# A conditioned two-layer decoder trunk: six instead of four weight pieces held by row tile at the hand-over between stages

## What was changed

Leaving chunks of eight pieces now hold six pieces by row tile, not four; the four-piece one still holds four. The two transposing units come after the third and fourth held piece, no longer after the third and last of four. In the arriving chunk that follows an eight-piece one, the table load, the squares and the root of row tile 0 (ScalarE) and the merge, the partial sum, the reciprocal and the scaling (VectorE) stand ahead of the split of piece 0; the first two units of row splits on both engines come ahead of piece 3, where the first came ahead of piece 2. The merge now precedes the partial sum in all arrivals. In the last MLP one modulation load of the chunk behind the arriving one moves from piece 1 to piece 6.

```diff
+HOLD_LONG = 6
-ADA_GATE_B = after((1, 3, 5, 7), (0, 2, 4, 6), (0, 2, 4, 6))
+ADA_GATE_B = after((3, 5, 6, 7), (0, 2, 4, 6), (0, 2, 4, 6))
...
             def gemm_leave(par, pairs, hi, lo, side=None, units=True):
                 claim_main(par)
-                for j in range(pairs - HOLD):
+                hold = HOLD_LONG if pairs == PIECES else HOLD
+                for j in range(pairs - hold):
...
-                for j in range(pairs - HOLD, pairs):
+                for j in range(pairs - hold, pairs):
                     held.append((j, next_piece()))
                     last = piece(par, pairs, hi, lo, *held[-1], (0,))
                 last.then_inc(tile_done, 1)
                 for j, s in held:
                     piece(par, pairs, hi, lo, j, s, (1,)).then_inc(mm_done, 1)
-                    if units and j == pairs - 2:
+                    if units and j == (pairs - 4 if hold == HOLD_LONG else pairs - 2):
                         unit(0)
-                if units:
-                    unit(1)
+                    if units and j == (pairs - 3 if hold == HOLD_LONG else pairs - 1):
+                        unit(1)
...
-            def arrive(before, sections):
+            def arrive(before, sections, long=True):       # ScalarE
                 units = [high_unit(u, sections) for u in range(2 * T)]
-                side = {2: [load_sqrt, *before, tile_root(0), units[0]], 3: [units[1], tile_root(1)], 4: units[2:4]}
+                early = [load_sqrt, *before, tile_root(0)]
+                side = {0: early if long else [], 2: [*([] if long else early), *units[0:0 if long else 1]],
+                        3: [*units[0 if long else 1:2], tile_root(1)], 4: units[2:4]}
...
-            def arrive(keep=False, soon=False):
+            def arrive(keep=False, long=True):             # VectorE
...
-                early = [sum_part, leave(0), tile_recip(0), stage_unit(0)]
-                if soon:
-                    early = [leave(0), sum_part, tile_recip(0), stage_unit(0)]
-                side = {0: early if soon else [],
-                        2: [*([] if soon else early), units[0], leave(1, 2), *kept[0]],
-                        3: [units[1], tile_recip(1), stage_unit(2), *kept[1], counted],
+                early = [leave(0), sum_part, tile_recip(0), stage_unit(0)]
+                if long:
+                    side = {0: early, 3: [units[0], leave(1, 3), *kept[0]]}
+                else:
+                    side = {0: early, 2: [units[0], leave(1, 2), *kept[0]], 3: []}
+                side = {**side, 3: [*side[3], units[1], tile_recip(1), stage_unit(2), *kept[1], counted],
                         4: [units[2], *kept[2], units[3], *kept[3]]}
```

More of the change, by code:

```diff
@@ L1125, in mlp @@
             def mlp(final, sections):
-                chunk(PIECES, arrive([squares_of(2)], sections))
+                chunk(PIECES, arrive([squares_of(2)], sections, final))
                 def relu_rows():
@@ L1664, in mlp @@
             def mlp(ada, first_ada):
-                chunk(0, PIECES, arrive(soon=bool(ada)))
+                chunk(0, PIECES, arrive(long=not ada))
                 def mid_rows():
```

## The computation

```
h = modulate(rms_norm(x, norm_g[layer, 0]), shift_t, scale_t)
y = mixer_a(...) if layer < N_A_LAYERS else mixer_b(...)      # attention, ends in "@ w_o"
x = x + gate_t[:, None, :] * y
h = modulate(rms_norm(x, norm_g[layer, 1]), shift_m, scale_m)
x = x + gate_m[:, None, :] * sq_relu_mlp(h, mlp_w1[layer], mlp_w2[layer])

def rms_norm(t, gain):
    y = t32 * lax.rsqrt(jnp.mean(t32 * t32, axis=-1, keepdims=True) + NORM_EPS)
    return (y * gain.astype(jnp.float32)).astype(t.dtype)
def sq_relu_mlp(h, w1, w2):
    return jnp.square(jax.nn.relu(h @ w1)) @ w2
```

## Where the time went without the edit

| | |
|---|---|
| median of 3 runs | 2406.0 us (2403.98 to 2406.04) |
| profiled execution | 2406.45 us, span 2404.6 us, mean granted clock 0.996 |
| PE (TensorE matmuls) busy | 2344.9 us, 98% |
| DVE (VectorE) busy | 1800.7 us, 75% |
| ACT (ScalarE) busy | 1261.2 us, 52% |
| weight pieces, DMA | x800, 512 KB, 4.3 us from issue to landing |
| weight split, ACT and DVE | 1058 and 1223 ns each |
| HBM | 276 GB/s over the span |

### Its profile

The page is one execution under the profiler, slowest core; times in us unless marked ns, Lnnn a source line. Parts: engine busy times, 40 slices in busy tenths (PEclk is TensorE's granted clock), DMA queues, the critical chain, the costliest instruction groups (busy, mean ns, idle before and its releaser), DMA issues.

```text
span 2404.6 us, 28885 instructions
## 1 busy us (share of the span) xinstructions
PE 2344.9 (98%) x11297; PEld 1932.3 (80%) x11297; DVE 1800.7 (75%) x2344; ACT 1261.2 (52%) x2145; POOL 51.5 (2%) x82
## 2 busy tenths in 40 slices
PE   6899999999999999999999999999999999999999
PEld 3368888887888888888887878878788888888887
DVE  6777887878999878888797888769875555555554
ACT  3166566467544544634546676654753553553543
POOL 3000000001000000000001000000100000000000
PEclk8999999999999999999999999999999999999999
DMA  9977987956999888888795987747785556555555
GB/s 391 424 289 272 353 301 283 339 182 247 378 378 353 328 300 336 302 326 334 285 367 203 331 301 261 274 169 289 296 293 193 190 186 194 190 187 193 189 188 172
DMA packets 150999, 665.36 MB, mean 277 GB/s; under 512 B 17392, under 2 KB 17872, under 8 KB 121424
## 3 DMA queue, kind: packets, MB, share of 16 engines
q1 hardware_dynamic: 150864, 663.53, 75.6%
HBM read 661.33 MB, written 2.13 MB: 276 GB/s over the span
## 4 chain that ended last, share of the span: by engine, by line
PE 79%; DVE 8%; DMA 7%; ACT 5%; issue 1%; SPq 0%; ACTq 0%; DVEq 0%
PE main L492 18%; PE main L404 14%; PE main L406 14%; PE main L405 14%; PE main L493 9%; DMA qT<-ada 4%; DVE w_lo L1221 3%; DVE ada_raw L1228 2%; DMA ada_raw<-ada 2%; DMA w_raw<-w 2%; PE main L418 2%; PE main L420 2%; PE main L419 2%; ACT w_hi L829 1%; DVE qT L1228 1%
## 5 line engine op out<-in xcount | busy, mean ns | idle before, releaser
L829 ACT ACTIVATE w_hi<-w_raw 128x1024 fp32r<-128x1024 f32 x776 | 816.1, 1058 | 817.2 <-DMA w_raw<-w 812.6
L1221 DVE TENSOR_TENSOR w_lo<-w_raw,w_hi 128x1024 fp32r<-128x1024 f32 x776 | 940.4, 1223 | 386.0 <-ACT w_hi L829 379.5
L492 PE MATMUL main<-hT,w_hi 128*128 128x512 f32 x1856 | 654.6, 398 | 0.0
L1228 DVE CUSTOM_DVE_ANT_0 ada_raw<-ada_raw,c_row,biasc 128x2048 f32<-128x2048 f32 x208 | 492.2, 2366 | 51.7 <-DMA ada_raw<-ada 50.1
L493 PE MATMUL main<-hT,w_lo 128*128 128x256 f32 x1856 | 520.2, 280 | 0.0
L492 PEld LDWEIGHTS main<-hT,w_hi 128*128 128x128 f32 x1856 | 348.6, 188 | 86.0
L404 PE MATMUL main<-w_hi,mid_hi 128*128 128x512 f32 x960 | 373.9, 389 | 0.3 <-DVE w_lo L1221 0.3
L405 PE MATMUL main<-w_lo,mid_hi 128*128 128x512 f32 x960 | 373.5, 389 | 0.0
L406 PE MATMUL main<-w_hi,mid_lo 128*128 128x512 f32 x960 | 373.5, 389 | 0.0
L404 PE MATMUL main<-w_hi,hT 128*128 128x512 f32 x880 | 353.8, 402 | 0.6 <-ACTq L873 0.6
L493 PEld LDWEIGHTS main<-hT,w_lo 128*128 128x128 f32 x1856 | 350.3, 189 | 0.3
(11 more groups left out here) (225 smaller groups left out, 1749.0 us busy)
## 6 DMA issues: line engine op xcount, KB each, us to landing
w_raw<-w SPq DMA_DIRECT2D x800, 512.0 KB, 4.3
ada_raw<-ada SPq DMA_DIRECT2D x208, 1024.0 KB, 7.1
qT<-ada SPq DMA_DIRECT2D x16, 1024.0 KB, 11.1
gate<-gate_rows SPq DMA_DIRECT2D x4, 1024.0 KB, 7.8
xs<-x SPq DMA_DIRECT2D x1, 2048.0 KB, 7.8
out<-xs SPq DMA_DIRECT2D x3, 512.0 KB, 6.7
out<-xs SPq DMA_DIRECT2D x2, 256.0 KB, 2.5
st_a<-lamb SPq DMA_DIRECT2D x1, 256.0 KB, 19.5
```

The source lines that it names most:

```text
L492: pe.matmul(banks[f][:, :], w_hi[:, s, wc], hT[:, :, kt, :], start=(kt == 0), stop=False)
L829: act.activation(w_hi[:, s, :], w_raw[:, s, :], ACT.Copy).then_inc(hi_done, 1)
L1221: dve.tensor_tensor(w_lo[:, s, :], w_raw[:, s, :], w_hi[:, s, :].bitcast(F32), ALU.subtract).then_inc(lo_done, 1)
L1228: dve.tensor_tensor_reduce(piece, piece, c_row[:, :], gain, biasc[:, section, kt:kt + 1], ALU.mult, ALU.add, out).then_inc(ada_used, 1)
```

## Forecast, written ahead of the run

TensorE was taken to bound the kernel wherever the change acts; +1 to -1 us at the first hand-over and +1.5 to +4 at the second were put at +1 in all, giving 2407 us, range 2402.5 to 2411.5.

## Measured

Run time stayed within half a per cent, up by 0.36%.

The changed kernel takes 2414.31 us (median of 7, 2411.08 to 2421.15) against 2406.0 us (median of 7, 2403.98 to 2408.18): a ratio of 1.0036, 95% interval 1.0027 to 1.0045, slower by some 8.7 us by that ratio. The profiled execution took 2412.68 us with a span of 2410.9 us.

The account below looks back on a forecast made before the run.

Parts of the forecast that it names:

- TensorE bounds the hand-overs: Before, in and behind both hand-overs TensorE runs or waits only for short gaps, so gaps there reach the end unchanged.
- At the second hand-over the weights come too late: Second hand-over: fifth piece wanted at 1671.0, delivered by VectorE at 1674.4; wait grows from 0.7 to about 3.4 us.
- ScalarE splits the first rows behind the third arriving piece: Both hand-overs: refilled slots take 4.6 us to land, delaying the first row split; TensorE idles 1.7 to 2 us each.
- First hand-over about +1 to -1 us: First hand-over: net effect of late weights and full slots against the chain's shrinking old waits, +1 to -1 us.
- The 1.6 us of late weights expected here: First hand-over: a wait for late weights like that at the second, expected at 1.6 us.
- In all +1 us: Whole kernel: both hand-overs' terms taken together, stated as +1 us.
- +1.5 to +4: Second hand-over: net effect of late weights and full slots against the chain's shrinking old waits, +1.5 to +4 us.
- the longer cover: Both hand-overs: two more half pieces of 1.36 us each cover the chain from finished first rows to their split.
- The waits of 1.24 and 0.86 us in the arriving chunk: Second hand-over: TensorE's present losses, counted in the about 7 us that can be won, though not all of it goes.

## Review

### Why the prediction failed: right waits, too small a sum

The main cause of the loss is that six half pieces in a row take weights at twice the rate of whole ones, faster than split pieces are supplied, and then hold all six slots until they are done. With four pieces held again, the two transposing units back in their places with them, and everything else of the change kept, the kernel was back at 0.9994 of the time before (0.9984 to 1.0004), against 1.0036 (1.0027 to 1.0045) for the whole change. The new order of the steps by itself costs nothing that these runs can tell.

- *TensorE bounds the hand-overs, so each gap there reaches the end unchanged.* Right that it reaches the end: the second hand-over grew from 52.7 to 56.5 us, and the second MLP, from its first turned matmul to its last chunk, took 665.42 us in both traces, so nothing was made up. Not always unchanged: behind some waits the granted clock fell to 0.5 for 3.4 us, and no term of the costs held this. One such stretch, from 1396.6 us, makes most of the 1.9 us that the changed kernel's trace lost between the two hand-overs.
- *At the second hand-over the weights come too late, and the leaving chunk ends 2.7 us later.* Right in size: its waits for split weights went from 0.72 to 3.21 us, 2.5 us more, though in two parts, 1.69 us at the third held piece and 1.52 us at the fifth, where only the fifth was expected to wait. It is shown, not argued: with the three modulation loads and dot products taken out of the leaving chunk, both waits vanished, the stage went from 56.5 to 53.1 us, and the kernel's ratio from 1.0036 to 1.0015.
- *ScalarE splits the first rows behind the third arriving piece, whose slot is freed late: 1.7 to 2 us per hand-over.* Right, a little larger: 2.2 and 2.5 us. With the row split put ahead of the arriving weights the wait at the second fell to 0.22 us, and the ratio to 1.0020 (1.0009 to 1.0030), which still touches the whole change's interval. Not all of that is a net gain: at the second 1.24 us came back at the third arriving piece, and at the first 2.19 us became 0.20 us and 1.87 us at the third.
- *First hand-over about +1 to -1 us.* Too favourable, as far as can be told. The two traces show 65.6 us in both, but with the change there alone the ratio was 1.0011 (1.0000 to 1.0022), about 2.6 us (0 to 5.3), and that trace had waits of 0.91 and 3.57 us and 6.8 us at half the clock. The 1.6 us of late weights expected here showed as anything from 0 to 1.56 us in the traces with six pieces held here. The hand-over took 63.6 to 65.6 us in the three traces with four pieces held here and 64.1 to 68.5 us in the five with six; half-rate stretches fall in either group.
- *In all +1 us.* This is the step that failed, in two ways. The stated terms, +1 to -1 and +1.5 to +4, have their middle at +2.75 us, so the sum was set below its own terms, and no row stands for the difference. And the terms were too small: even their upper ends make +5 us, against some 8.7 us measured. With the change at the second hand-over alone the ratio was 1.0022 (1.0012 to 1.0032), about 5.3 us (2.9 to 7.7); the hand-over grew by 5.1 us in that trace, with a half-rate stretch of 3.4 us in it, and by 3.8 us in the trace of the whole change, with none. So the waits fit the term's upper end, and the fall of the clock lies outside it.
- *The last chunk was left out of the sum.* It holds six pieces too, and it has no arrival behind it that could gain from them. It took 23.0 to 23.1 us in place of 21.5 in three of the four traces with six pieces there, because a held piece was split 1.2 to 1.3 us too late; in the trace of the whole change it did not happen.

Cured of both waits at the second hand-over, the kernel was at 1.0011 (1.0002 to 1.0020) with that hand-over at 51.6 us, shorter than the 52.7 us of before. Of the 1.1 us, 0.72 us is the old wait for split weights and 0.21 us the old wait for scaled rows; whether the longer cover or the moved loads took the larger one away is not shown, as the loads were not moved with four pieces held. The waits of 1.24 and 0.86 us in the arriving chunk, which the change was also meant to shorten, stayed at 1.29 and 0.91 us. What remains open is how the rest splits between the first hand-over, the last chunk, and the granted clock: it fell to 0.5, the 1.2 GHz level, between no and two times a trace behind 1240 us, each time within a wait of 1.8 to 3.6 us or up to 1.4 us after one. Whether the change makes such falls more frequent is not shown: the mean granted clock of the changed kernel's seven runs was 0.9931, that of the kernel before 0.9948 over 35 runs and 0.9942 over 21, but a mean does not say where the stretches lie. In such a stretch matmuls start 0.43 us apart in place of 0.23 us (PE of the changed kernel, first hand-over):

```profile
1286.29 0.39 PE L420 MATMUL main<-w_lo,hT 128*128 128x512 f32 x1
1286.52 0.40 PE L421 MATMUL main<-w_hi,hT 128*128 128x512 f32 x1
...
1288.36 0.63 PE L421 MATMUL main<-w_hi,hT 128*128 128x512 f32 x1
1288.79 0.63 PE L419 MATMUL main<-w_hi,hT 128*128 128x512 f32 x1
```

So a 3.4 us stretch costs about 1.6 us, an estimate from these distances, when TensorE has work throughout: eight matmuls start in it in place of fifteen. The Trainium skill ("TensorE: Matmul & The Clock Gate", Part 1) gives two levels of this clock, 1.2 and 2.4 GHz, set by recent activity; the traces agree, with 0.5 and 1.0 granted. The Trainium skill also calls, in the same part, the moment of the rise to full speed variable from run to run, which no run here shows, as each kernel has one trace. The length of a wait does not settle whether the clock falls: at the same transposes of the queries it fell at 1395.5 us behind a wait of 2.18 us in the kernel with the modulation loads moved, and the kernel before waited 2.25 us and kept the full clock.

### What to carry to other kernels

Working through pieces by halves to cover a serial chain doubles the rate at which the pieces are taken and delays the release of their buffers; before holding more of them, compare when each piece is ready in the trace with when the faster run will want it, including what else the splitting engine does in that chunk. Where engines run fixed lists, a step that needs no new buffer should stand ahead of one that waits for a buffer to be refilled, and a trace must tell whether the wait went or only moved. And sum the terms as they stand, with every chunk that takes the change and with what a new wait may cost in clock: hopes without a row should not pull the sum down.

### What was not expected of the hardware

The granted clock fell behind single short waits, and not behind all of them: a half-rate stretch began at 1287.4 us, 1.4 us after the end of a 2.19 us wait, and at 1396.6 us just as a wait of 2.56 us ended, while a wait of 2.46 us at 1691.6 us in the same trace was followed by none. A wait of about the same length thus costs some 1.6 us more in one trace than in another. The changed kernel's seven runs spread over 10.1 us (2411.08 to 2421.15) and the seven of before over 4.2 us, but 35 other runs of the kernel before spread over 10.6 us (2402.67 to 2413.27), so the spread can't be put down to the change.
